# Convolution states through contiguous buffers, eight more weight slots for the first units, x asked for earlier

## The diff under test

Three things are changed.

1. The convolution states no longer go by DMA straight between HBM and the strided arrays that the taps read (runs of 30 or 16 f32). They land in buffers laid out as in HBM (`d_old`, `a_old`), and POOL, idle until then, copies them to the strided arrays; the new states are copied by POOL to such buffers too (`d_new`, `d_last`, `a_new`) and stored from there. The four loads and four stores of 120 KB, one per group of D, become one load and one store of 480 KB. Whoever waited for the loads waits for POOL (`states_moved`).
2. Units 0 to 15 use eight more raw slots, which lie where `hi` and `lo` begin to be written from unit 16 on. Units 0 to 7 and 12 to 15 go there, 8 to 11 to the ring. So the first 12 units are asked for without a wait, not the first 4.
3. The rest of x (four pieces of 784 KB) is asked for behind units 2, 3, 5 and 7, not 4, 6, 8 and 10; ACT and DVE take its k-tiles at units 2 to 11 (one at each of 2 to 5, then two), not at 0 to 9. The constants are asked for at unit 20, not 16.

The diff, less three hunks in which a wait for `d_stored` changes its count from 16 * (1 + GT) to 32:

```diff
@@ -186,6 +186,8 @@
         raw = sb("raw", [P, RING, UK * P])
+        with nc.sbuf_tensor("raw_first", [P, 2 * RING, UK * P], F32) as raw_first:
+            pass
@@ -196,6 +198,7 @@
         c_rv = sb("c_rv", [P, 2, GT, NS])
+        a_old, a_new = sb("a_old", [P, GT, 2, NS]), sb("a_new", [P, GT, 2 + 2 * NS])
@@ -290,6 +293,8 @@
         d_w = wk(in0 + 3160, GT, NS, TAPS)
+        d_old = wk(in0 + 3160, GT, NS, TAPS - 1)
+        d_new, d_last = Y[:, 8:12, 0:NS * (TAPS - 1)].rearrange("p g (b t) -> p g b t", b=NS), wk(OFF_RSTD, GT, TAPS - 1)
@@ -323,8 +328,17 @@
+        FIRST = 2 * RING
+        first_landed = raw_landed[RING:]
+        def first_slot(u):
+            return u if u < FIRST else u - FIRST if FIRST + RING <= u < 2 * FIRST else None
         def raw_slot(u):
+            if first_slot(u) is not None:
+                return raw_first[:, first_slot(u), :]
@@ -335,13 +349,15 @@
+            if first_slot(u) is not None:
+                return first_landed[first_slot(u)], 16 * (u // FIRST + 1)
             d = u - U_OUT
             if d < RING:
-                return raw_landed[u % RING], 16 * (u // RING + 1)
+                return raw_landed[u % RING], 16 * (1 if u < 2 * FIRST else u // RING - 2)
             if d < RING + ONCE:
                 return once_landed[d - RING], 16
             r, n = (d - ONCE) % DEEP, (d - ONCE) // DEEP + 1
-            return raw_landed[r], 16 * (n + U_OUT // RING) if r < RING else 16 * n
+            return raw_landed[r], 16 * (n + U_OUT // RING - 3) if r < RING else 16 * (n + (1 if r < 2 * RING else 2))
@@ -420,7 +436,7 @@
             if part == 0:
-                dve.wait_ge(S("states_loaded"), 16 * (GT + 1))
+                dve.wait_ge(S("states_moved"), 2)
@@ -780,7 +796,7 @@
-            return (u,) if u < 8 else (2 * u - 8, 2 * u - 7) if u < 12 else ()
+            return (u - 2,) if 2 <= u < 6 else (2 * u - 8, 2 * u - 7) if 6 <= u < 12 else ()
@@ -829,16 +845,13 @@
             if u == 12:
-                for j in range(GT):
-                    act.dma_start(d_us[:, j, :, 0:TAPS - 1], A["st_d"][:, j, :, :]).then_inc(S("states_loaded"), 16)
-                act.dma_start(a_us[:, :, 0:2, :], A["st_a"]).then_inc(S("states_loaded"), 16)
+                act.dma_start(d_old, A["st_d"]).then_inc(S("d_old_loaded"), 16)
+                act.dma_start(a_old[:, :, :, :], A["st_a"]).then_inc(S("a_old_loaded"), 16)
                 act.dma_start(c_sh, A["st_shift"]).then_inc(S("c_loaded"), 16)
             if u == 18:
-                act.wait_ge(S("d_u"), 1 + 2 * GT)
-                act.wait_ge(S("states_loaded"), 16 * (GT + 1))
-                act.dma_start(O["conv_d_p"], d_up[:, :, NP:NP + TAPS - 1]).then_inc(S("d_stored"), 16)
-                for j in range(GT):
-                    act.dma_start(O["conv_d_s"][:, j, :, :], d_us[:, j, :, 1:TAPS]).then_inc(S("d_stored"), 16)
+                act.wait_ge(S("states_moved"), 4)
+                act.dma_start(O["conv_d_p"], d_last).then_inc(S("d_stored"), 16)
+                act.dma_start(O["conv_d_s"], d_new).then_inc(S("d_stored"), 16)
@@ -1115,7 +1128,7 @@
                     act.wait_ge(S("y_moved"), 2)
-                    act.wait_ge(S("conv_a_stored"), 32)
+                    act.wait_ge(S("states_moved"), 6)
@@ -1212,8 +1225,9 @@
             act.dma_start(c_v, pt[:, 8:8 + GT, :]).then_inc(S("c_again"), 16)
-            act.dma_start(O["conv_a_p"], a_up[:, :, NP:NP + 2]).then_inc(S("conv_a_stored"), 16)
-            act.dma_start(O["conv_a_s"], a_us[:, :, 1:3, :]).then_inc(S("conv_a_stored"), 16)
+            act.wait_ge(S("states_moved"), 6)
+            act.dma_start(O["conv_a_p"], a_new[:, :, 0:2]).then_inc(S("conv_a_stored"), 16)
+            act.dma_start(O["conv_a_s"], a_new[:, :, 2:].rearrange("p g (t b) -> p g t b", t=2)).then_inc(S("conv_a_stored"), 16)
@@ -2017,6 +2031,8 @@
                 act.wait_ge(unit_done, split_before(u) + 1)
+            elif u < 2 * FIRST + RING:
+                act.wait_ge(unit_done, u - 2 * FIRST + 1)
@@ -2027,7 +2043,9 @@
                 before = u - RING if d < RING else u - DEEP - ONCE if d < DEEP + ONCE + RING else u - DEEP
-                if RING <= u < U_OUT + RING or d >= DEEP + ONCE:
+                if FIRST + RING <= u < 2 * FIRST + RING:
+                    before = u - FIRST
+                if FIRST + RING <= u < U_OUT + RING or d >= DEEP + ONCE:
@@ -2042,7 +2060,7 @@
-            half, X_AT = KT // 2, (4, 6, 8, 10)
+            half, X_AT = KT // 2, (2, 3, 5, 7)
@@ -2052,7 +2070,7 @@
                     load_x(X[:, ks, rest], f"staged{c}", ks, rest)
-                if n == 16:
+                if n == 20:
@@ -2078,6 +2096,23 @@
+        @block.gpsimd
+        def _(pool):
+            copy = nc.gpsimd.tensor_copy
+            rows = "p g b t -> p (g b) t"
+            pool.wait_ge(S("d_old_loaded"), 16)
+            copy(d_us.rearrange(rows)[:, :, 0:TAPS - 1], d_old.rearrange(rows)).then_inc(S("states_moved"), 1)
+            pool.wait_ge(S("a_old_loaded"), 16)
+            copy(a_us[:, :, 0:2, :], a_old[:, :, :, :]).then_inc(S("states_moved"), 1)
+            pool.wait_ge(S("states_moved"), 1)
+            pool.wait_ge(S("d_u"), 1 + 2 * GT)
+            copy(d_new, d_us[:, :, :, 1:TAPS]).then_inc(S("states_moved"), 1)
+            copy(d_last, d_up[:, :, NP:NP + TAPS - 1]).then_inc(S("states_moved"), 1)
+            pool.wait_ge(S("a_u"), 1 + 2 * GT)
+            pool.wait_ge(S("states_moved"), 2)
+            copy(a_new[:, :, 0:2], a_up[:, :, NP:NP + 2]).then_inc(S("states_moved"), 1)
+            copy(a_new[:, :, 2:].rearrange("p g (t b) -> p g t b", t=2), a_us[:, :, 1:3, :]).then_inc(S("states_moved"), 1)
@@ -2105,7 +2140,7 @@
                             pe.wait_ge(S("x_own"), k + 1)
-                        last = nc.tensor.matmul(gp[:, par, 1, 0:P], raw[:, s, kt * P:(kt + 1) * P], x_own(k), start=(k == 0), stop=(k == KT - 1))
+                        last = nc.tensor.matmul(gp[:, par, 1, 0:P], raw_slot(u + q)[:, kt * P:(kt + 1) * P], x_own(k), start=(k == 0), stop=(k == KT - 1))
```

More of the change, by code:

```diff
@@ L854, in act_in @@
                 act.wait_ge(S("norm_src"), 1)
-                act.wait_ge(S("d_stored"), 16 * (1 + GT))
+                act.wait_ge(S("d_stored"), 32)
                 for t, n in ((b_cos, "cos"), (b_sin, "sin"), (wk(in0 + 8760, 512), "qdec")):
@@ L955, in evict @@
                     dve.wait_ge(S("d_done"), 1)
-                    dve.wait_ge(S("d_stored"), 16 * (1 + GT))
+                    dve.wait_ge(S("d_stored"), 32)
                 if h:
```

## What the kernel has to compute

```python
proj = rmsnorm(x, g_mix) @ w_in
pa, pb, pc, pd = split(proj)
# A: short gated conv, 3 taps
u_ext = concatenate([st_a, a_c * a_h], axis=1)
y_a = a_b * causal_dwconv(u_ext, conv_a_w)
new_a = u_ext[:, -2:]
# D: GLU, depthwise conv of 31 taps, layernorm, swish
ud_ext = concatenate([st_d, d1 * sigmoid(d2)], axis=1)
y_d = silu(layernorm(causal_dwconv(ud_ext, conv_d_w) + conv_d_b))
new_d = ud_ext[:, -30:]
# then B (retention), C (RWKV-7), w_out, cross attention, the MLP
```

## Where the time went without the edit

| | before |
|---|---|
| time, median of 3 | 1373.89 us (1369.53 to 1376.12) |
| profiled execution, its own time | 1380.27 us |
| profiled execution, span | 1378.5 us (cores 1356.7 to 1378.5) |
| PE busy | 1241.4 us, 90% |
| DVE busy | 883.9 us, 64% |
| ACT busy | 614.9 us, 45% |
| packets under 512 B | 22248 of 110938 |

### Profiler output for the unedited kernel

How to read it: one execution, slowest core, us unless ns; L and a number is a source line. 1 busy time by engine, 2 the same in 40 slices (tenths; PEclk the granted TensorE clock), 3 DMA queues, 4 the chain that set the end, 5 groups by cost and what they waited for, 6 DMA issues and landing times.

```text
span 1378.5 us, 23084 instructions; the slowest of 8 cores (1356.7 to 1378.5 us)
## 1 busy us (share of the span) xinstructions
PE 1241.4 (90%) x9380; PEld 943.9 (68%) x9380; DVE 883.9 (64%) x1446; ACT 614.9 (45%) x771; POOL 0.2 (0%) x4
## 2 busy tenths in 40 slices
PE   5887699999998599999999886989999999999997
PEld 5786699899997599998887543435555555544544
DVE  4475443344368466666666674557888888887876
ACT  3320211222321233333334554546777777766665
POOL 0000000000000000000000000000000000000000
PEclk8898799999999699999999998999989888999999
DMA  6949844453546655444446799857999999999996
GB/s 177 273 101 70 223 138 134 131 155 117 161 153 197 150 157 143 139 136 138 139 134 214 254 317 333 265 202 245 332 331 325 337 333 333 330 332 335 336 329 216
DMA packets 110938, 305.57 MB, mean 222 GB/s; under 512 B 22248, under 2 KB 38632, under 8 KB 110188
## 3 DMA queue, kind: packets, MB, share of 16 engines
q1 hardware_dynamic: 80656, 277.61, 63.3%
q10 hardware_dynamic: 30176, 26.48, 8.6%
HBM read 294.72 MB, written 9.33 MB: 221 GB/s over the span
## 4 chain that ended last, share of the span: by engine, by line
PE 59%; DMA 22%; DVE 11%; ACT 4%; issue 2%; ACTq 2%; SPq 0%; DVEq 0%
PE gp L1818 20%; PE gp L2095 8%; DMA work<-in_w_down 8%; PE gp L2108 5%; DMA raw<-in_w_in 5%; DVE lo L355 4%; PE mp L1082 4%; PE mp L1065 3%; PE gp L1065 3%; PE gp L1082 3%; ACT hi L2020 3%; DMA raw<-in_w_q 2%; PE mp L1297 2%; PE gp L1297 2%; DMA proj_scratch<-work 2%
## 5 line engine op out<-in xcount | busy, mean ns | idle before, releaser
L2020 ACT ACTIVATE hi<-raw 128x1024 fp32r<-128x1024 f32 x214 | 225.8, 1058 | 409.0 <-DMA raw<-in_w_in 118.8
L355 DVE TENSOR_TENSOR lo<-work,hi 128x1024 fp32r<-128x1024 f32 x236 | 286.3, 1224 | 89.7 <-ACT hi L2020 85.9
L355 DVE TENSOR_TENSOR lo<-raw,hi 128x1024 fp32r<-128x1024 f32 x214 | 260.0, 1220 | 88.5 <-ACT hi L2020 86.5
L2020 ACT ACTIVATE hi<-work 128x1024 fp32r<-128x1024 f32 x236 | 248.6, 1058 | 105.8 <-PE gp L1818 57.8
L1818 PE MATMUL gp<-hi,own_parts 128*65 128x512 f32 x832 | 275.4, 414 | 16.7 <-DVE lo L355 11.0
L2095 PE MATMUL gp<-x_parts,hi 128*128 128x260 f32 x1088 | 205.8, 291 | 15.0 <-DVE lo L355 15.0
L2095 PEld LDWEIGHTS gp<-x_parts,hi 128*128 128x128 f32 x1088 | 174.0, 195 | 16.7 <-DVE lo L355 10.5
L1818 PEld LDWEIGHTS gp<-hi,own_parts 128*65 128x65 f32 x832 | 114.9, 144 | 101.0 <-issue 19.5
L1818 PE MATMUL gp<-hi,hidden_parts 128*65 128x512 f32 x512 | 164.4, 403 | 10.4 <-DVE lo L355 9.9
L1818 PE MATMUL gp<-lo,own_parts 128*65 128x512 f32 x416 | 171.3, 412 | 0.0
L2095 PE MATMUL gp<-x_parts,lo 128*128 128x260 f32 x544 | 156.9, 288 | 0.0
(11 more groups left out here) (352 smaller groups left out, 1492.8 us busy)
## 6 DMA issues: line engine op xcount, KB each, us to landing
raw<-in_w_in SPq DMA_DIRECT2D x100, 512.0 KB, 5.5
work<-in_w_up SPq DMA_DIRECT2D x86, 512.0 KB, 9.9
work<-in_w_down SPq DMA_DIRECT2D x86, 512.0 KB, 16.1
raw<-in_w_up SPq DMA_DIRECT2D x42, 512.0 KB, 10.4
raw<-in_w_down SPq DMA_DIRECT2D x42, 512.0 KB, 16.1
raw<-in_w_k SPq DMA_DIRECT2D x32, 512.0 KB, 4.4
raw<-in_w_v SPq DMA_DIRECT2D x32, 512.0 KB, 3.7
work<-in_w_out SPq DMA_DIRECT2D x22, 512.0 KB, 6.8
```

Of the source, the lines that this page charges most:

```text
L355: nc.vector.tensor_tensor(lo[:, u % RING, :], raw_slot(u), hi[:, u % RING, :].bitcast(F32), ALU.subtract).then_inc(lo_made, 1)
L2020: nc.scalar.activation(hi[:, u % RING, :], raw_slot(u), ACT.Copy).then_inc(hi_ready, 1)
```

## Timing with the edit

Run time went down by 2.6%.

| | before | after |
|---|---|---|
| time, median | 1375.01 us (1369.53 to 1379.52) | 1340.33 us (1335.9 to 1381.68) |
| ratio, 95% interval | | 0.9739 (0.9688 to 0.979) |
| profiled execution, its own time | 1380.27 us | 1340.84 us |
| profiled execution, span | 1378.5 us (core 6) | 1339.1 us (core 4) |
| packets under 512 B | 22248 | 13192 |

The change takes 34.7 us off. Measured a second time, on a chip where the kernel before takes longer, and beside new runs of it there, it was 1350.43 against 1390.31 us, ratio 0.9717 (0.9696 to 0.9739).

A forecast was written before the change was run, and what follows sets the result against it. The prediction took PE to bound the projection, but to stand still in its first 165 us for others' reasons. Gains of 14 + 5 + 17 + 2 - 2 = 36 us gave 1338 us, 1322 to 1355 eight times in ten.

The forecast's parts named there:

- The first 16 units, 14 us expected from bandwidth: Units 0 to 15: with only bandwidth left, unit 16 starts at about 50 us instead of 64.5, gaining 14 us.
- the prediction's sum: Data moved before unit 16: 18 units of 512 KB, 3.2 MB of x and 1 MB of its last columns, 13.5 MB.
- The state loads, 5 us from one wait of 4.8, and 2 us of clock: At unit 17: loads holding ACT's queue 11.03 us become one short issue, 5 us; fewer idle stretches keep the clock up, 2 us.
- the 7: The 5 us expected from the state loads together with the 2 us expected from a higher clock.
- The state stores, 17 us: At the norm of D: stores hold ACT's queue 13.84 us, delaying a C tile's store, DVE and PE; 14.3 plus 3 us gained.
- POOL slows DVE, 2 us back: While DVE makes the taps: POOL's copies might slow it, which no row shows; 2 us given back.
- the way to the other side: POOL's copies take tens of us, DVE slows, the norm of D stalls PE 45 us: about 1383 us; slower given 0.03.
- Nothing given back behind 165 us: After 165 us: weights follow PE through four slots, so nothing is saved up and the gain should stay.
- the terms 14, 5 + 2, 17 and -2: Expected us from the first units, state loads plus clock, state stores, and POOL slowing DVE.
- the sum of 36: Total gain expected over the whole kernel: 14 + 5 + 17 + 2 - 2 = 36 us.
- a first term: Units 0 to 15: the 14 us expected from an earlier start of unit 16.
- a second: State loads and clock: 5 us from PE's wait at unit 17 and about 2 us from a higher clock.

## Afterwards

### Why the prediction was right

The main cause of the measured 34.7 us (1375.01 to 1340.33) is that the convolution states no longer cross the DMA engines as packets of 120 B from and to strided arrays. With that change alone the kernel gained 15 us (1373.17 to 1358.15); the four stores of D's new states alone, put back into the changed kernel on ACT's queue, cost 17.2 us (1350.43 to 1367.64). The order of x, the second cause, starts the first split unit (unit 16) 9.5 us sooner when changed alone. Starts below are medians of the eight cores; "mean" and "squares" are the two small products for the norm of D.

1. *The first 16 units, 14 us expected from bandwidth.* Right in mechanism, a little too large: unit 16 started at 63.3 us before and at 52.2 after, 11.1. The prediction counted from 64.5 us, the slowest core's start, to about 50. By the start of unit 16 a core had moved 15.2 MB (median of the eight) and not the 13.5 MB of the prediction's sum; on the slowest core DMA ran at 184 GB/s in the first 10 us and at 302 to 340 from there on. What the prediction didn't part is which piece does it. With x asked for earlier and worked on behind the k-tiles that PE needs first, but still four slots, unit 16 started at 53.8; the eight slots bring 1.6 us more there and about 3.7 us of time (ratio 0.9918 with them, 0.9945 without).
2. *The state loads, 5 us from one wait of 4.8, and 2 us of clock.* These terms were mis-sized. From unit 16 to the mean of D the time fell from 59.5 to 47.7 us, 12 for the 7: PE's idle time there fell by 8.7 us (10.0 to 1.3) and its busy time for the same products by 3.3 (50.0 to 46.7), at a higher granted clock. The prediction took the longest of five waits for split units and left the rest of their 12.8 us (4.2 after) at nothing. The clock gave another 3.8 us ahead of unit 16, so about 7 in all. Nor is the 12 all the loads' doing: with the states changed alone this stretch shrank by 7.4 us, with slots and x alone by 5.
3. *The state stores, 17 us.* Right: mean to squares went from 20.1 to 3.9 us, 16, all of it idle time of PE. The path was as read: stores of C's tiles stand behind the small packets, land late (19.8 us), DVE can't free the staging buffer, PE waits for the squares.
4. *The reason given for 3 was incomplete.* The prediction spoke of ACT's queue being held for 13.84 us. With the same strided stores issued by POOL, ACT free, the kernel was still 9.3 us slower than with contiguous ones: the packets fill the shared engines (30 us at 66 GB/s in the kernel before), and other transfers are late in turn. There a unit of weights took 21.5 us to land, but what PE stood for, 3.4 to 7.4 us on every core in the middle of a unit, was by the order of events a 16 KB load of its own instructions, some 15 to 21 us late. How the 17.2 us of the stores from ACT divide between the held queue and the busy engines isn't shown, as POOL's went out 16 us earlier.
5. *POOL slows DVE, 2 us back.* Too much: POOL's two copies of 960 columns take 0.99 and 1.10 us, and one of DVE's 120 tap operations took 1009 ns for a median of 277, so 0.7 us. The fear that tens of us go to POOL, which was the way to the other side, found nothing.
6. *Nothing given back behind 165 us.* Right but for some 2 us: squares to the last full product, 266.6 us before and 268.2 after.

So the terms 14, 5 + 2, 17 and -2 stand against 11, 12, 16 and almost nothing for POOL; with some 2 us lost later that is 37 in the span of the profiled executions (cores' median 1367.1 to 1329.9), and 34.7 in the times. That the sum of 36 came so near is in part luck: a first term 3 us too large and a second 5 us too small stand against each other. The two parts alone gain 15 us (states) and 11 us (slots and x), the whole 35, and 40 on the chip where the kernel before takes 1390 us. One overlap is visible: with the states alone changed, ACT waits 6.2 us for the weights of unit 17, which are asked for behind seven constants; with x and slots alone, its instruction order is held there by the state loads. It doesn't explain the excess of some 9 us, for from unit 16 to the mean the parts already add up (7.4 + 5 against 12). The excess stays open. So does what the state loads cost by themselves, since no run put them back alone.

### What to carry to other kernels

When the DMA view shows full engines and few GB/s, look for runs of a few dozen bytes on either side of a transfer, and who stands behind it: here the bill was paid by other transfers (tile stores, weights, even the program's own instructions), and moving the issue to another engine, at an earlier time, changed which. A contiguous buffer and a strided copy of 1 us on an idle engine was the cheap way here. When gaps of PE are removed, price the short waits as well as the longest, and the products behind each gap at the clock they ran at: here the clock was about 7 of the 39 us gained up to the squares of D. Read such a share from all cores, for the slowest one showed twice the median's in its stretch (7.0 us against 3.4). And in the first microseconds, look at what an in-order engine does ahead of the one thing that PE needs.

### What was not expected of the hardware

Four stores of 120 KB in 120-byte runs, 480 KB in all, kept the 16 DMA engines busy at 9 tenths or more for most of 30 us (with the other transfers that ran beside them). Issued by POOL the same stores show as 192 packets of 2.5 KB (ACT's queue shows 4199 in a like window), yet took 76.3% of the engines' time in 28 us: fewer and larger packets did not make them cheap. Why not is not shown. And the loads of instructions stand among the other transfers: with those stores from POOL, PE stopped for 6.5 us within a unit, with nothing in the profile that it waited for, and the instruction queue's next 16 KB came at 93.5 to 94 us where the whole change has them at 72 to 73.

POOL and DVE do meet. The taps' row in the kernel after, 55 to 92 us (ns min/median/max), and POOL's copy in the timeline (start, us):

```profile
L433 DVE SCALAR_TENSOR_TENSOR work<-work,prm x120: 270/277/1009, 57.5 to 91.2; 128x64 f32<-128x64 f32 x120
```

```profile
63.04 1.10 POOL L2109 COPY work<-work 128x960 f32<-128x960 f32 x1 [6.75 <-DVE work L419]
```

Before, the longest of the 120 took 294 ns. The one of 1009 ns starts at 63.2 us, within the copy of 1.10 us, and every core has one of 1001 to 1102 ns. By the Trainium skill, "SBUF — State Buffer", SBUF: two separate sides, DVE operations with two SBUF inputs and a POOL operation that reads SBUF exclude each other for a whole instruction; one long operation, not many slightly longer ones, agrees with it.
